# Local and memory attention as one ring of 24 units

### What does this kernel compute?

```python
scores = jnp.einsum("bnqkgd,bnskd->bnkgqs", qb, kw) * (D ** -0.5)      # local, masked
probs = softmax(concat([scores, sink]))[..., :-1]
o_swa = jnp.einsum("bnkgqs,bnskd->bnqkgd", probs, vw)
...
s = jnp.einsum("bqhd,bmhd->bhqm", q_m, mem_k) * (HEAD_DIM ** -0.5)     # memory
o_mem = jnp.einsum("bhqm,bmhd->bqhd", softmax(s), mem_v)
...
q_i, k_i, v_d, w_i = split(h @ w_in)                                   # index branch
```

### What was edited?

Each engine runs one loop over all 24 units. In each of the last eight iterations ScalarE rounds one piece of the index weights, as its last step, and VectorE subtracts it, as its last step. VectorE normalises unit u-1 ahead of the low half of unit u-3, where the low half came first. ScalarE empties the memory queries' banks one iteration earlier, between the exponentials and the copy of the transposed probabilities. The memory units' scores use the two score buffers in the other order, so that the first of them goes into the buffer that the local units use.

```diff
@@ -979,19 +979,21 @@
                     act.wait_ge(at_od[u % 2], 32 * (u // 2))
                 A_(oh[u % 2][:, :], bank[2 + u % 2][:, 0:256], ACT.Copy).then_inc(at_oh, 1)
 
-            def attend(u0, u1):
-                for u in range(u0, u1 + 2):
-                    if u < u1:
+            def attend():
+                for u in range(NSWA + 10):
+                    if u < NSWA + 8:
                         att_exp(u)
-                    if u0 <= u - 1 < u1:
-                        att_pt(u - 1)
-                    if u0 <= u - 2:
-                        att_oh(u - 2)
-                    if u1 == NSWA and u % 4 == 1 and u > 1:
+                    if u in (4, 8, 12, 16):
                         n = u // 4 - 1
                         act.wait_ge(qm_mm, n + 1)
                         A_(q_mT[:, 4 * (n // 2) + 2 * (n % 2):4 * (n // 2) + 2 * (n % 2) + 2, :],
                            XB[n % 2][:, :].rearrange("p (k q) -> p k q", q=256), ACT.Copy, scale=0.125).then_inc(qm_ev, 1)
+                    if 0 <= u - 1 < NSWA + 8:
+                        att_pt(u - 1)
+                    if u >= 2:
+                        att_oh(u - 2)
+                    if NSWA <= u < NSWA + 8:
+                        split_hi(C_IDX, 0, 20, (u - NSWA,))
 
             for r in range(16):
                 if r == 0:
@@ -999,9 +1001,7 @@
                 if r == 8:
                     split_hi(C_QM, 1, 12)
                 rope_evac(r, r // 8, r % 8)
-            attend(0, NSWA)
-            split_hi(C_IDX, 0, 20)
-            attend(NSWA, NSWA + 8)
+            attend()
             for r in range(16, 24):
                 rope_evac(r, 3, r % 8)
                 split_hi(C_GATE, 1, None, [r - 16])
@@ -1495,7 +1495,7 @@
                 if u >= 3:
                     dve.wait_ge(at_tr, u - 2)
                 for i in range(4):
-                    x = (bank if kind == "swa" or u % 2 else XB)[i // 2][:, (i % 2) * nk:(i % 2 + 1) * nk]
+                    x = (XB if kind == "mem" and u % 2 else bank)[i // 2][:, (i % 2) * nk:(i % 2 + 1) * nk]
                     if kind == "swa":
                         m, least = smask[:, 256 - nk:256], sink[:, 4 * g + i:4 * g + i + 1]
                     else:
@@ -1521,14 +1521,16 @@
                 dve.wait_ge(at_oh, u + 1)
                 tt(ol[u % 2][:, :], bank[2 + u % 2][:, 0:256], oh[u % 2][:, :].bitcast(f32), ALU.subtract).then_inc(at_ol, 1)
 
-            def attend(u0, u1):
-                for u in range(u0, u1 + 3):
-                    if u < u1:
+            def attend():
+                for u in range(NSWA + 11):
+                    if u < NSWA + 8:
                         att_scores(u)
-                    if u0 <= u - 3:
+                    if 0 <= u - 1 < NSWA + 8:
+                        att_norm(u - 1)
+                    if u >= 3:
                         att_lo(u - 3)
-                    if u0 <= u - 1 < u1:
-                        att_norm(u - 1)
+                    if NSWA <= u < NSWA + 8:
+                        split_lo(C_IDX, 0, (u - NSWA,))
 
             for r in range(16):
                 if r == 0:
@@ -1538,9 +1540,7 @@
                 rope_products(r, 4 + r, r // 8, r % 8)
             link(nc.vector.memset(zero[:, :], 0.0))
             dve.wait_ge(r_tr, 16)
-            attend(0, NSWA)
-            split_lo(C_IDX, 0)
-            attend(NSWA, NSWA + 8)
+            attend()
             for b in range(2):
                 dve.wait_ge(at_od[b], 16 * (NSWA + 8))
 
@@ -2238,10 +2238,14 @@
             def att_scores(u):
                 kind, b, g = UNITS[u]
                 nk = P if kind == "swa" and b == 0 else 256
-                if kind == "swa" and u:
+                if u and u <= NSWA:
                     pe.wait_ge(at_s, u)
                 elif kind == "mem":
                     pe.wait_ge(at_s, u - 1)
+                if u == NSWA:
+                    pe.wait_ge(qm_ev, 3)
+                elif u == NSWA + 1:
+                    pe.wait_ge(qm_ev, 4)
                 for i in range(4):
                     par, c = i % 2, (2 * g + i // 2)
                     hs = slice(64 * par, 64 * par + 64)
@@ -2250,7 +2254,7 @@
                     else:
                         l_, r_ = q_mT[hs, 4 * c + b // 2, (b % 2) * P:(b % 2 + 1) * P], k_mT[hs, c, :]
 
-                    l = mm((bank if kind == "swa" or u % 2 else XB)[par][:, (i // 2) * nk:(i // 2 + 1) * nk], l_, r_, start=True, stop=True)
+                    l = mm((XB if kind == "mem" and u % 2 else bank)[par][:, (i // 2) * nk:(i // 2 + 1) * nk], l_, r_, start=True, stop=True)
                 l.then_inc(at_sc, 1)
 
             def att_transposes(u):
@@ -2302,16 +2306,16 @@
                 if k0 == 6:
                     l.then_inc(qm_mm, 1)
 
-            def attend(u0, u1):
-                att_scores(u0)
-                for u in range(u0, u1 + 2):
-                    if u + 1 < u1:
+            def attend():
+                att_scores(0)
+                for u in range(NSWA + 10):
+                    if u + 1 < NSWA + 8:
                         att_scores(u + 1)
                     if u < NSWA:
                         memory_queries(u)
-                    if u0 <= u - 1 < u1:
+                    if 0 <= u - 1 < NSWA + 8:
                         att_transposes(u - 1)
-                    if u0 <= u - 2:
+                    if u >= 2:
                         att_out(u - 2)
 
             pe.wait_ge(n_lo, 24)
@@ -2324,10 +2328,7 @@
                     rope_transposes(r - 2, (r - 2) // 8, (r_q, r - 1))
             pe.wait_ge(r_ev, 16)
             pe.wait_ge(group_free, 20)
-            attend(0, NSWA)
-            pe.wait_ge(at_ol, NSWA)
-            pe.wait_ge(qm_ev, 4)
-            attend(NSWA, NSWA + 8)
+            attend()
             pe.wait_ge(at_ol, NSWA + 8)
 
             def gate_steps(n, k0, k1):
```

### Where does the old version spend its time?

One profiled execution on the slowest core, in us unless ns is written; L12 is line 12 of the kernel. 1 busy time (PEld: TensorE's weight loads), 2 busy tenths in 40 slices (PEclk: granted clock), 3 DMA queues, 4 the chain that ended last, 5 costly groups with the idle time before them and its releaser, 6 DMA issues.

```text
span 2766.1 us, 32782 instructions
## 1 busy us (share of the span) xinstructions
PE 2509.3 (91%) x11852; PEld 2037.6 (74%) x11852; DVE 1592.0 (58%) x2780; ACT 1215.0 (44%) x2236; POOL 862.1 (31%) x756
## 2 busy tenths in 40 slices
PE   4997899997879799999999989987598999999997
PEld 3765778885668677777888867876486888877885
DVE  5357459875463687875545843335747444355675
ACT  6146357736212545444434443225415555543343
POOL 0222422221140255653243300004102656514142
PEclk9999999998999999999999989999898999999998
DMA  4102123334152267768755422222232444395344
GB/s 153 44 20 75 43 69 96 96 102 149 51 178 96 75 197 231 220 212 260 279 166 163 134 95 74 79 77 79 85 134 70 151 161 148 129 345 181 131 155 143
DMA packets 190128, 369.77 MB, mean 134 GB/s; under 512 B 13692, under 2 KB 58372, under 8 KB 189716
## 3 DMA queue, kind: packets, MB, share of 16 engines
q1 hardware_dynamic: 177620, 340.46, 37.5%
q10 hardware_dynamic: 8064, 14.68, 1.4%
q0 software_dynamic: 4288, 12.60, 1.4%
HBM read 266.95 MB, written 100.74 MB: 133 GB/s over the span
## 4 chain that ended last, share of the span: by engine, by line
PE 73%; DVE 12%; DMA 5%; ACT 5%; issue 4%; POOL 2%; SPq 0%; DVEq 0%; ACTq 0%; POOLq 0%
PE bank L2167 9%; PE bank L2168 9%; PE bank L2169 9%; PE bank L2536 7%; PE bank L2538 7%; PE bank L2537 7%; PE bank L2510 5%; PE bank L2512 5%; PE bank L2511 5%; DMA ada<-in_w_ada 3%; DVE ada_sum L1824 2%; PE bank L2344 1%; PE bank L2345 1%; PE bank L2346 1%; DVE w_lo L1414 1%
## 5 line engine op out<-in xcount | busy, mean ns | idle before, releaser
L2510 PE MATMUL bank<-hq_hi,wq_hi 128*128 128x512 f32 x896 | 354.8, 396 | 17.3 <-DVE hq_lo L1832 11.2
L2536 PE MATMUL bank<-ring_b_hi,ring_a_hi 128*128 128x512 f32 x896 | 351.3, 392 | 13.8 <-DVE xs L1877 8.4
L2512 PE MATMUL bank<-hq_hi,wq_lo 128*128 128x512 f32 x896 | 352.6, 394 | 0.0
L2511 PE MATMUL bank<-hq_lo,wq_hi 128*128 128x512 f32 x896 | 351.9, 393 | 0.0
L2537 PE MATMUL bank<-ring_b_lo,ring_a_hi 128*128 128x512 f32 x896 | 350.3, 391 | 0.0
L2538 PE MATMUL bank<-ring_b_hi,ring_a_lo 128*128 128x512 f32 x896 | 350.1, 391 | 0.0
L1919 DVE TENSOR_TENSOR ring_a_lo<-a_raw,ring_a_hi 128x1024 fp32r<-128x1024 f32 x112 | 146.3, 1306 | 233.4 <-ACT ring_a_hi L1242 233.2
L1242 ACT ACTIVATE ring_a_hi<-a_raw 128x1024 fp32r<-128x1024 f32 x112 | 118.7, 1060 | 341.2 <-PE bank L2538 320.7
L2510 PEld LDWEIGHTS bank<-hq_hi,wq_hi 128*128 128x128 f32 x896 | 170.4, 190 | 57.7 <-DVE hq_lo L1832 15.9
L1771 DVE TENSOR_TENSOR wq_lo<-unit_raw,wq_hi 128x512 fp32r<-128x512 f32 x160 | 159.2, 1001 | 87.3 <-ACT wq_hi L1108 85.2
L2536 PEld LDWEIGHTS bank<-ring_b_hi,ring_a_hi 128*128 128x128 f32 x896 | 169.0, 189 | 53.3 <-DVE xs L1877 7.4
(11 more groups left out here) (452 smaller groups left out, 5810.8 us busy)
## 6 DMA issues: line engine op xcount, KB each, us to landing
a_raw<-hidden_scratch SPq DMA_DIRECT2D x112, 512.0 KB, 3.3
hidden_scratch<-hidden SPq DMA_DIRECT2D x32, 1024.0 KB, 5.1
w_raw<-in_w_in SPq DMA_DIRECT2D x104, 256.0 KB, 2.9
ada<-in_w_ada SPq DMA_DIRECT2D x96, 256.0 KB, 3.0
hidden_scratch<-hidden SPq DMA_DIRECT2D x32, 768.0 KB, 4.7
unit_raw<-in_w_mlp_in SPq DMA_DIRECT2D x16, 1024.0 KB, 8.3
b_raw<-in_w_mlp_out SPq DMA_DIRECT2D x32, 512.0 KB, 4.6
unit_raw<-in_w_ff SPq DMA_DIRECT2D x16, 1024.0 KB, 5.3
```

Source lines behind the costliest of these rows:

```text
L2510: mm(o, lh[:, q, :], rh[:, q, :], start=(fresh and q == 0), stop=False, skip_group_check=True)
L2511: mm(o, lh[:, q, :], rl[:, q, :], start=False, stop=False, skip_group_check=True)
L2512: l = mm(o, ll[:, q, :], rh[:, q, :], start=False, stop=(q == 3), skip_group_check=True)
L2536: mm(o, ra_hi[r][:, e, js], rb_hi[r][:, e, :], start=(fresh and v == 0 and e == 0), stop=False, skip_group_check=True)
```

### What were the times without the change?

| what | measured |
|---|---|
| time, median of three | 2768.08 us |
| the profiled execution | 2767.88 us, span 2766.1 us |
| TensorE busy over the span | 2509.3 us (91%) |
| VectorE / ScalarE busy over the span | 1592.0 us (58%) / 1215.0 us (44%) |
| TensorE in 205 to 242 us (local units) | 36.26 of 37.00 us busy, granted clock 1.00 |
| TensorE in 242 to 264 us (between the loops) | 9.39 of 22.00 us busy, granted clock 0.82 |
| TensorE in 264 to 285 us (memory units) | 15.97 of 21.00 us busy, granted clock 0.87 |
| TensorE in 285 to 306 us (memory units) | 13.51 of 21.00 us busy, granted clock 0.92 |
| TensorE in 306 to 330 us (index products) | 23.98 of 24.00 us busy, granted clock 1.00 |
| last local unit: its transposes start | 246.92 us |
| VectorE, scores of the first memory unit, with the negated maximum | 259.07 to 260.73 us |
| VectorE, normalisation of the first memory unit starts | 262.97 us |
| the last low half of a memory unit ends | 305.98 us |

### What happened to the run time?

Slower: a run takes 0.63% more time than it did.

The changed kernel took 2788.22 us (median of four runs, 2779.76 to 2792.13) against 2768.03 us for the kernel before (four runs, 2763.04 to 2772.65). The ratio is 1.0063, with a 95% interval from 1.0049 to 1.0078: slower, by about 17 us by the ratio and 20 us by the medians. The profiled execution of the changed kernel took 2779.76 us, its fastest, with a span of 2778.0 us.

The account below looks back on a forecast made before the run. Local units were taken as bound by TensorE, memory units by a loop through three engines. 16 us lost to the longer loop less 9 us gained, plus about a third of 16 us for the clock, gave 2780 us (2771 to 2792 us).

Parts of the forecast that it names:

- The main cause: Memory units: VectorE's subtraction of a weight piece waits for ScalarE's rounding, closing a longer loop; about 16 us lost.
- The seam: Between local and memory units: first memory normalisation starts near 254 us instead of 262.97 us, about 9 us gained.
- The length of the turn: Memory units: one turn about 7.6 us against 5.15 us, costing about 16 us over seven turns.
- The clock: TensorE in the memory units: granted clock may fall to 1.2 GHz; 16 us if in all turns, about a third taken.
- The other side: Memory units: split doesn't close the loop, units about 4.7 us, end near 2757 us; faster by over 0.2%: 0.05.

### Why was the prediction right?

The change was to remove an idle stretch between local and memory attention. It did, and lost more than it gained, because it closed a longer loop through three engines. The forecast was 2780 us (2771 to 2792 us); the measured median is 2788.22 us, 20 us over the kernel before (17 us by the ratio, 1.0063), inside the range and 8 us above the middle.

**The main cause, as forecast.** In each of the last eight iterations VectorE subtracts a piece of the index weights as its last step, and waits for ScalarE to have rounded it. ScalarE rounds it behind the high half of a unit's output; TensorE makes that output behind transposes that wait for VectorE's normalisation in the same iteration; and VectorE takes up the next scores only behind the subtraction. A turn is the time from one memory unit's normalisation to the next one's. In the changed kernel VectorE waited 27.1 of 52 us for that rounding, and the seven turns from the first to the last normalisation took 58.9 us instead of 35.2 us. With the subtraction moved to the next iteration, and nothing else, the kernel took 2751.55 us and a turn 3.90 us; with the rounding moved ahead of the exponentials, and nothing else, 2749.83 us and 3.90 us. In both the eight pieces are still split one to a turn, so the wait cost the time and not the work.

In the changed kernel TensorE had the scores of the next unit ready at 257.2 us, and VectorE then sat idle for 4.55 us before the subtraction at 264.64 us; yet it began on these scores only at 265.18 us, behind the subtraction. The Trainium skill, "PSUM — Partial Sum Buffer", section "Engine vs sequencer instructions", has the queues of ScalarE and VectorE as strictly first in, first out. The trace agrees, by the 0.54 us from the start of the subtraction to the start of the scores.

**The seam.** Forecast as a gain of 9 us from joining the loops. Counted from TensorE's first product of the memory queries, the first memory unit's normalisation came 9.6 us earlier (80.2 against 89.8 us). Not all of it is the joining: with VectorE's old order put back into the changed kernel it came 7.6 us earlier, and with the new order alone in the kernel before 3.6 us earlier. And it could have been more: VectorE's wait for the first rounding, 7.92 us, stands ahead of this normalisation, and with the loop opened by either edit it came another 4.7 to 4.9 us earlier. The forecast had no term for either.

**The length of the turn.** Forecast as 7.6 us from single durations, 16 us lost over the seven turns. With TensorE kept busier by products that nobody reads, a turn at the full clock took 7.24 us. By an estimate that sets the slow transposes and outputs in the changed kernel's chain to their times at the full clock, the seven turns would take about 48.6 us, 13.4 us more than before. So this term was right in kind and somewhat too large.

**The clock.** Forecast as a risk: up to 16 us if all turns ran at 1.2 GHz, of which a third, 5 us, was taken. The granted clock fell to about 0.75 in the memory units, and eight transposes took up to 1.97 us, against 1.09 us at the full 2.4 GHz. By the same estimate the clock cost about 10.4 us of the seven turns; the filling took 7.0 us off them while the clock rose to 0.92 and 0.84. So this term was mis-sized, 5 us for about 10 us. The Trainium skill, "TensorE: Matmul & The Clock Gate", section "HAM oscillation — how this bites in real kernels", describes a loop whose waits (there for a DMA) send TensorE back to the slow clock in every round; here the trace agrees in part. The outputs of all the memory units in the chain were slow (2.27 to 2.83 us against 1.52 us before), but three of the eight groups of transposes, which come right behind the wait, still ran in 1.09 to 1.10 us, two of them behind waits of 3.57 and 3.60 us.

**How close the sum came.** The loop and the clock together were forecast as 21 us and measured as 23.7 us, so two errors of opposite sign nearly cancelled, and that part of the agreement is luck. In the profiled execution the stage from TensorE's first product of the memory queries to its first index product became 14.0 us longer, against 12 us forecast. That this execution ended at 2779.76 us, next to the forecast, is chance: it was the fastest of four, at a mean granted clock of 0.960, and the others took 2787.87 to 2792.13 us at 0.954 to 0.957. The stretch behind the attention, with the same instructions, differed by up to 12.9 us between the traces of the seven kernels (2460.1 to 2473.0 us), and TensorE's busy time for its 10,506 matrix instructions rose with it from 2276.5 to 2291.8 us; so a single trace tells the stage better than the end. Why TensorE's speed differs there between executions stays open, and with it some 3 to 6 us of the measured loss.

**The other side.** Strongest against the forecast was that the engines run far enough apart for the split not to close the loop; the kernel would then end near 2757 us. That is what happened as soon as one of the two steps was moved, at 2750 to 2752 us. The order of two steps on one engine decided between 17 to 20 us lost and about as much gained (ratios 1.0063 and 0.9928 to runs of the kernel before).

### What carries over to other kernels?

When side work is spread over the turns of a pipeline through several engines, follow its own wait around the circle: if a step at the end of one engine's turn waits for a step that another engine does behind this turn's results, the units no longer overlap. Put such a producer at the front of its turn, or its consumer one turn later; here either took the turn from 7.3 to 9.4 us down to 3.9 us, with the same work in each. Of a change with several parts, time the parts alone: VectorE's new order, the normalisation ahead of the low half, gained 0.6% by itself in the kernel before (2754.75 us), and the change as a whole hid it. It is also most of what the open loop gained: in the traces the stage became 14.5 us shorter by the new order alone and about 23 us shorter with the loops joined as well, and the intervals of these total times overlap.

### What was not expected?

The clock cost about twice its share in the sum, and it rests on the loop: with VectorE's old order put back into the changed kernel the loop grew by one step of 0.42 us, 2.9 us in seven turns, but the seven turns grew by 5.7 us, while the granted clock fell to 0.66 and then to 0.50. The way back was as strong: with the loop open, by either edit, TensorE was granted 1.00 between 264 and 285 us without any work added for it.
